# The samples' product of B with x, as sixteen scaled copies per sample on ScalarE

## The chip, the cores and the metric

The kernel runs on one core of a Trainium2 chip. The metric is the device time of one execution in microseconds (us). The kernel before takes 887.42 us, the median of three runs (885.99 to 887.5).

## The reference, cut to what matters

One inference step of a hybrid decoder layer for a prompt of 256 tokens and eight samples of one token each: a combined input projection, three branches (Mamba-2 SSD, sliding window attention, cross-attention into a memory), a gated merge, an output projection and a mixture of 32 experts. The change touches the SSD state of the eight samples, in which a sample's chunk is one token long. Per sample and head that is:

```python
h_new = h * exp(dt * a) + dt * x[:, None] * B[None, :]   # (64, 128) per head, B shared by 8 heads
y     = (h_new * C[None, :]).sum(-1)                      # C shared likewise
```

h_new is returned as s_ssm, y goes on into the branch.

## The kernel before, in words

A sample's state is 32 heads x 64 x 128 numbers, held as a tile HS of 128 partitions x 16 blocks (j) of 128 (n). Two such tiles (HS[0], HS[1]) alternate over the samples, and so do two tiles BB with the sample's row of B (columns 0 to 511, four groups of 128) and of C (512 to 1023) on all partitions. T2 is one scratch tile of 2048 columns; its place is that from which p_ssm, the prompt's state, is stored to memory. XS holds dt times x, EX[:, 1] the decay, and EX[:, 0] takes y: one number per partition, block and sample.

The order of work is written out by hand, for each engine a program of its own, joined by semaphores. Around the change the loop variable i counts the 40 feature tiles of the z and gate projections ("step i"). In a step TensorE makes the matmuls for one tile of 128 features (line 509) and beside them pieces of the attention branches; ScalarE evacuates the bank (line 1305) and takes exponentials; VectorE does maxima, probabilities and copies of turned probabilities. In steps 14 to 38 TensorE has two banks for the feature tiles, so step i waits for the evacuation of step i - 2. Sample b has steps 14 + 3b to 16 + 3b:

- ScalarE, step 14 + 3b, after its evacuations: the sixteen decays of the state, block by block with a scale per partition (line 1481), then state_decayed.
- VectorE, step 14 + 3b (piece 0): T2 = B's row times XS (line 1885), for sample 0 after p_ssm has been stored.
- VectorE, step 15 + 3b (piece 1): state + T2 (line 1889), then state_new.
- VectorE, step 16 + 3b (piece 2): T2 = state times C's row (line 1895), sum over n into EX[:, 0] (line 1896), then sample_y.
- GpSimd: waits for state_new and stores the state (line 1279), waits for sample_y and loads the rows of sample b + 2 (line 1249), waits for the store and loads the state of sample b + 2 (line 1237).
- SyncE loads the projections' weights W (1 MB for two steps, three buffers) and the samples' caches (a ring of two buffers), each when TensorE has used the one before.

Behind the loop VectorE adds y in three small passes (lines 2001 to 2003, samples_done and y_gated), splits Q and weight halves into a high and a low part (line 230), and TensorE begins the branches' projections (line 893). Behind those come the merge and the experts.

Of the kernel before, what the change touches and what calls it, by code (L numbers as in the profile page):

```python
# [8 lines left out]
P = 128  # L9
# [10 lines left out]
STATE = 128  # L20
# [3 lines left out]
XS_T = D_INNER // P  # L24
# [40 lines left out]
ALU = mybir.AluOpType  # L65
ACT = mybir.ActivationFunctionType
AX = mybir.AxisListType
# [58 lines left out]
def build_program(nc, ins, outs):  # L126
    ctx = ExitStack()
    with ctx:
# [37 lines left out]
        def sem(name):  # L166
            if name not in sems:
                sems[name] = ctx.enter_context(nc.semaphore(name))
                counts[name] = 0
            return sems[name]  # L170
# [28 lines left out]
        def done(eng, instruction, name):  # L199

            s = sem(name)
            counts[name] += 1
            instruction.then_inc(s, 1)
            eng.wait_ge(s, counts[name])
# [8 lines left out]
        EX = at("EX").rearrange("p (a j b) -> p a j b", a=2, b=BATCH_S)  # L213
        XS = tiles("XS", BATCH_S)
# [31 lines left out]
        T2 = at("S", 0, 2048)  # L246
        BB = [at("S", 2048, 3072), at("X", 4096, 5120)]
# [1052 lines left out]
        def _(act):  # L1300
            a = nc.scalar
# [47 lines left out]
            for i in range(4):  # L1349
                for mt in range(2):  # L1350
                    b = wait_filled(act, ("mv", i, mt))
                    drains(a.activation(MV[:, mt, CW * i:CW * (i + 1)], b[:, 0:CW], ACT.Copy,
                                        scale=at("ST", 62 + mt, 63 + mt)), ("mv", i, mt))
# [63 lines left out]
            for i in range(42):  # L1417
                if 14 <= i < 22:
# [3 lines left out]
                    for k in range(4):  # L1422
                        p = SMS[u % 2][:, 256 * k:256 * k + width]
# [3 lines left out]
                if 24 <= i < 28:  # L1427
                    h = i - 24
                    act.wait_ge(sem("mem_max"), h + 1)
                    b, p = wait_filled(act, ("ms", h)), SMS[h % 2]  # L1430
# [4 lines left out]
                                 scale=MEM_D ** -0.5, accum_out=at("ST", st + 3, st + 4)).then_inc(sem("exps"), 1)  # L1435
# [19 lines left out]
                if 10 <= i < 14:  # L1455
                    if i == 10:
                        wait_filled(act, ("y", 7))
                    g = i - 10
# [8 lines left out]
                if 17 <= i < 25:  # L1467
                    u = i - 17
                    g, blk = u // 2, u % 2
# [6 lines left out]
                if 14 <= i < 38 and (i - 14) % 3 == 0:  # L1476
                    b_ = (i - 14) // 3
                    act.wait_ge(sem(f"state_in{b_ % 2}"), 16 * (b_ // 2 + 1))
                    for j in range(XS_T):
                        h = HS[b_ % 2][:, j, :]  # L1480
                        last = a.activation(h, h, ACT.Copy, scale=EX[:, 1, j, b_:b_ + 1])  # L1481
                    last.then_inc(sem("state_decayed"), 1)
                if i == 28:
                    wait_drained(act, ("zg", 15))
                    a.activation(at("Z"), at("Z"), ACT.Silu).then_inc(sem("z_active"), 1)
# [3 lines left out]
                if i == 24:  # L1489
# [4 lines left out]
                                 scale=MEM_D ** -0.5, accum_out=at("ST", 34, 35)).then_inc(sem("sexp0"), 1)  # L1494
                    a.activation(SSM[:, MEM:MEM + P], b[:, MEM:MEM + P], ACT.Exp, bias=at("ST", 33, 34),
                                 scale=HD ** -0.5, accum_out=at("ST", 35, 36)).then_inc(sem("sexp1"), 1)
# [13 lines left out]
                if i == 39:  # L1510
# [5 lines left out]
                    for hh in range(2):  # L1516
# [3 lines left out]
                        last = a.activation(dst, src, ACT.Copy)  # L1520
# [15 lines left out]
            for first in (8, 16, 0):  # L1536
                g = G[:, first:first + 8, :]
# [27 lines left out]
            for t, rows in enumerate((P, P, BATCH_S)):  # L1565
                for half in range(2):
# [3 lines left out]
                                        scale=RTOK[0:rows, t:t + 1]), name)  # L1570
# [28 lines left out]
        def _(dve):  # L1599
            v = nc.vector  # L1600

            def link(ins_):
                done(dve, ins_, "vector_chain")
# [11 lines left out]
            for k in range(KT):  # L1615
                last = v.tensor_scalar(MN[:, k, :], MT[:, k, :], vec("gmem", k, k + 1), None, ALU.mult)
# [258 lines left out]

            def sample(b_, piece):
                H = HS[b_ % 2]
                if piece == 0:
                    if b_ == 0:
                        dve.wait_ge(sem("p_ssm_out"), 16)  # L1880
                    dve.wait_ge(sem(f"bb_in{b_ % 2}"), 16 * (b_ // 2 + 1))
                    t2 = T2.rearrange("p (g j n) -> p g j n", g=4, n=STATE)
                    bcast = BB[b_ % 2][:, 0:512].rearrange("p (g n) -> p g n", g=4).unsqueeze(2).to_broadcast([P, 4, 4, STATE])
                    xdt = XS[:, :, b_].rearrange("p (g j) -> p g j", g=4).unsqueeze(3).to_broadcast([P, 4, 4, STATE])
                    link(v.tensor_tensor(t2, bcast, xdt, ALU.mult))
                elif piece == 1:
                    dve.wait_ge(sem("state_decayed"), b_ + 1)
                    h2 = H.rearrange("p j n -> p (j n)")
                    done(dve, v.tensor_tensor(h2, h2, T2, ALU.add), "state_new")
                else:  # L1890
                    t2 = T2.rearrange("p (g j n) -> p g j n", g=4, n=STATE)
                    bcast = BB[b_ % 2][:, 512:1024].rearrange("p (g n) -> p g n", g=4).unsqueeze(2).to_broadcast(
                        [P, 4, 4, STATE])
                    h4 = H.rearrange("p (g j) n -> p g j n", g=4)
                    link(v.tensor_tensor(t2, h4, bcast, ALU.mult))
                    done(dve, v.tensor_reduce(EX[:, 0, :, b_], T2.rearrange("p (j n) -> p j n", n=STATE), AX.X,
                                              ALU.add), "sample_y")

            def branch_lows(first, end):
                for h in range(first, end):  # L1900
# [3 lines left out]
            for i in range(40):  # L1904
# [39 lines left out]
                if i == 14:  # L1944
# [4 lines left out]
                    for g in range(KV):  # L1949
                        own = FOURS[:, g].rearrange("p b (c j h) -> p b c j h", j=2, h=2)  # L1950
                        for j in range(2):
                            q_ = Q[:, 2 * g + j, SEQ:T].unsqueeze(2).unsqueeze(3).to_broadcast([P, 8, 8, 2])
                            last = v.tensor_tensor(own[:, :, :, j, :], q_, eye_half, ALU.mult)
                    done(dve, last, "sample_queries")
                if 14 <= i < 38:
                    sample((i - 14) // 3, (i - 14) % 3)
                if i in (21, 22):
                    part = i - 21
# [391 lines left out]
```

## Time and profile before

| | |
|---|---|
| median of three runs | 887.42 us |
| profiled execution, its own time | 888.5 us |
| its span in the profile | 886.7 us |
| TensorE matmul busy | 820.0 us, 92% |
| VectorE busy | 496.2 us, 56% |
| ScalarE busy | 306.4 us, 35% |
| GpSimd busy | 37.3 us, 4% |

The span is the time from the first to the last instruction in one profiled execution; the busy times are sums over it. Matmuls are pipelined and their ends are modelled, so a busy TensorE is not one at its peak. All times of rows are from that execution, in us from the span's start, where nothing else is said.

### The profile page before, as it was taken

What the parts mean: (1) busy time and instruction counts of PE and PEld (TensorE: products, weight loads), DVE (VectorE), ACT (ScalarE), POOL (GpSimd) and SP (SyncE); (2) the same over time, 40 slices, a digit from 0 to 9 for tenths busy, and PEclk for the clock granted to TensorE, in tenths of its full rate; (3) what the DMA queues carried; (4) which work ended last, traced back from release to release, by engine and by line L of the source; (5) the groups of instructions that cost most, each with busy time, mean ns of one, the idle gap of its engine ahead of it and who ended that gap; (6) DMA issues with size and microseconds to landing.
All of it is one profiled execution on the core that took longest, in us unless ns stands there. A gap on an engine that the chain in (4) does not pass through costs nothing.

```text
span 886.7 us, 14989 instructions
## 1 busy us (share of the span) xinstructions
PE 820.0 (92%) x6196; PEld 666.6 (75%) x6196; DVE 496.2 (56%) x904; ACT 306.4 (35%) x584; POOL 37.3 (4%) x50
## 2 busy tenths in 40 slices
PE   3999999999899999999998899999959999999886
PEld 3899999899777786678765799998946555555443
DVE  4462889584689538897868557576240323213222
ACT  4444446354343333544672735343120010100000
POOL 0000000000101001012111000000000000000000
PEclk9999999999999998999999899999957999999889
DMA  9335455265526348798899495745853999999994
GB/s 374 118 120 220 147 187 191 98 248 198 191 97 215 126 171 280 246 324 281 290 350 387 147 360 195 312 177 207 334 219 150 421 380 422 422 421 422 422 399 192
DMA packets 36399, 231.95 MB, mean 262 GB/s; under 512 B 3920, under 2 KB 4200, under 8 KB 12384
## 3 DMA queue, kind: packets, MB, share of 16 engines
q1 hardware_dynamic: 28512, 199.56, 57.7%
q0 software_dynamic: 7824, 31.51, 10.7%
q8 instruction: 44, 0.72, 0.3%
q14 instruction: 19, 0.16, 0.0%
HBM read 216.72 MB, written 15.37 MB: 262 GB/s over the span
## 4 chain that ended last, share of the span: by engine, by line
PE 65%; DVE 16%; DMA 13%; ACT 3%; issue 2%; SPq 0%; POOL 0%; DVEq 0%; ACTq 0%; POOLq 0%
PE bank L521 15%; PE bank L893 13%; PE bank L509 8%; DMA M<-in_w_exp_down 8%; PE bank L982 6%; PE bank L1000 4%; PE bank L1021 4%; PE bank L560 3%; PE bank L530 2%; DVE at_r L230 2%; PE bank L1031 2%; DMA W<-in_w_in 1%; DVE M L1792 1%; PE bank L593 1%; DMA out_p_ssm<-M 1%
## 5 line engine op out<-in xcount | busy, mean ns | idle before, releaser
L230 DVE TENSOR_TENSOR at_r<-W,at_r 128x1024 fp32r<-128x1024 f32 x100 | 121.2, 1222 | 98.4 <-ACT at_r L1329 65.1
L509 PE MATMUL bank<-HN,W 128*128 128x264 f32 x640 | 156.6, 400 | 3.4 <-DMA W<-in_w_in 3.4
L509 PEld LDWEIGHTS bank<-HN,W 128*128 128x128 f32 x640 | 124.1, 197 | 29.7 <-DMA W<-in_w_in 4.4
L521 PE MATMUL bank<-at_r,at_r 128*128 128x264 f32 (+1 forms) x1152 | 143.0, 286 | 2.2 <-DVE M L1631 2.2
L521 PEld LDWEIGHTS bank<-at_r,at_r 128*128 128x128 f32 x1152 | 141.6, 190 | 3.0 <-DVE at_r L230 2.4
L893 PE MATMUL bank<-at_r,at_r 128*128 128x264 f32 x960 | 123.4, 292 | 5.2 <-DVE at_r L230 5.2
L893 PEld LDWEIGHTS bank<-at_r,at_r 128*128 128x128 f32 x960 | 121.8, 195 | 5.9 <-DVE at_r L230 5.8
L1305 ACT ACTIVATE M<-bank 128x264 f32<-128x264 f32 (+4 forms) x110 | 43.2, 407 | 167.1 <-PE bank L509 86.1
L982 PE MATMUL bank<-M,W 128*128 128x128 f32 (+1 forms) x384 | 74.6, 328 | 3.3 <-DVE M L2156 3.3
L982 PEld LDWEIGHTS bank<-M,W 128*128 128x128 f32 (+1 forms) x384 | 57.0, 204 | 22.4 <-issue 6.2
L1329 ACT ACTIVATE at_r<-W 128x1024 fp32r<-128x1024 f32 x60 | 62.4, 1052 | 17.2 <-PE bank L521 13.2
L1000 PE MATMUL bank<-M,W 128*32 128x256 f32 x1024 | 59.4, 391 | 0.9 <-DVE W L2166 0.9
L1415 ACT ACTIVATE at_r<-W 128x1024 fp32r<-128x1024 f32 x40 | 41.7, 1054 | 52.3 <-DMA W<-in_w_br_ssm 25.2
L1000 PEld LDWEIGHTS bank<-M,W 128*32 128x32 f32 x1024 | 32.8, 113 | 26.3 <-issue 6.3
L1021 PE MATMUL bank<-M,W 128*32 128x512 f32 x256 | 35.7, 703 | 10.8 <-DMA M<-in_w_exp_down 8.7
L2166 DVE COPY W<-bank 128x512 f32<-128x512 f32 x8 | 5.5, 691 | 69.9 <-PE bank L982 69.9
L1031 PE MATMUL bank<-M,W 128*128 128x264 f32 x128 | 37.0, 412 | 3.4 <-DVE W L2187 0.8
L1481 ACT ACTIVATE M<-M 128x128 f32<-128x128 f32 x128 | 38.2, 391 | 2.0 <-DMA M<-in_state_ssm 2.0
L1031 PEld LDWEIGHTS bank<-M,W 128*128 128x128 f32 x128 | 19.8, 188 | 24.5 <-DVE HN L2196 10.9
L2196 DVE TENSOR_TENSOR HN<-HN,bank 128x264 f32<-128x264 f32 x64 | 27.4, 428 | 13.0 <-PE bank L1031 12.4
L1021 PEld LDWEIGHTS bank<-M,W 128*32 128x32 f32 x256 | 9.6, 126 | 29.8 <-issue 20.8
L2177 DVE TENSOR_TENSOR W<-bank,W 128x256 f32<-128x256 f32 x8 | 3.4, 424 | 48.9 <-PE bank L1000 48.9
(329 smaller groups left out, 928.1 us busy)
## 6 DMA issues: line engine op xcount, KB each, us to landing
W<-in_w_in SPq DMA_DIRECT2D x42, 1024.0 KB, 4.9
M<-in_w_exp_gate SPq DMA_DIRECT2D x32, 1024.0 KB, 17.6
M<-in_w_exp_up SPq DMA_DIRECT2D x32, 1024.0 KB, 19.5
M<-in_w_exp_down SPq DMA_DIRECT2D x28, 1024.0 KB, 14.8
W<-in_w_mem_kv SPq DMA_DIRECT2D x8, 1024.0 KB, 7.1
M<-in_mem_kT SPq DMA_DIRECT2D x8, 1024.0 KB, 5.9
M<-in_state_ssm POOLq DMA_DIRECT2D x8, 1024.0 KB, 8.9
out_s_ssm<-M POOLq DMA_DIRECT2D x8, 1024.0 KB, 7.9
```

The lines of the kernel that those rows point to most:

```text
L230: return eng.tensor_tensor(low, x, high.bitcast(F32), ALU.subtract)
L509: mm = pe.matmul(bank[:, 0:n], w[:, k, P * c:P * (c + 1)], x[:, k, 0:n], start=(k == 0), stop=(k == KT - 1))
L521: mm = pe.matmul(bank[:, 0:n], w[:, k, :], x_[:, k, 0:n], start=(k + i == 0), stop=(k == KT - 1 and i == 2))
L893: mm = pe.matmul(bank[:, 0:T], w[:, k, :], x_[:, k, :], start=(first and k + i == 0), stop=(last and k == KT - 1 and i == 2))
L982: mm = pe.matmul(psum[4 + k // 4][:, P * (k % 4):P * (k % 4 + 1)], HTOK[0:rows, t, P * k:P * (k + 1)], ONE[0:rows, t].rearrange("p j s -> ...
L1000: mm = pe.matmul(psum[bank][SLOTS * j:SLOTS * (j + 1), 0:D_FF], HG[:, k, SLOTS * j:SLOTS * (j + 1)], piece(kind, buf, j)[:, k, :], start=( ...
L1021: mm = pe.matmul(psum[2 + half][SLOTS * j:SLOTS * (j + 1), :], ACTT[:, f, SLOTS * j:SLOTS * (j + 1)], piece("down", buf, j)[:, FF_T * half ...
L1031: pe.matmul(psum[6 + m % 2][:, 0:T], DOWNED[:, P * m:P * (m + 1)], BACK, start=True, stop=True).then_inc(sem("tile_filled"), 1)
L1305: drains(a.activation(dst, b[0:rows, 0:n] if src is None else src(b), ACT.Copy), name)
L1329: a.activation(like_raw(w_split(name, c)[0], name), raw_half(name, c), ACT.Copy).then_inc(sem(f"high_ready{c}"), 1)
L1415: a.activation(branch_high(h), branch_raw(h), ACT.Copy).then_inc(sem("branch_rounded"), 1)
L1481: last = a.activation(h, h, ACT.Copy, scale=EX[:, 1, j, b_:b_ + 1])
```

## The change

The product of B's row with XS leaves VectorE. ScalarE makes it in step 15 + 3b, as sixteen copies of a block of 128 columns of B's row, each with the scale XS of the block, into T2, after a wait for p_ssm's store (sample 0) or for the sum of the sample before, which is the last to read T2. It counts state_decayed once more. On VectorE piece 0 is the sum over n for the sample before, piece 1 is empty, and piece 2 is the addition and the product with C. Sample 7's sum comes in a step 38 of its own. GpSimd's program stays as it is; what it waits for (state_new, sample_y) comes in other steps.

```diff
--- before.py
+++ after.py
@@ -1480,6 +1480,17 @@
                         h = HS[b_ % 2][:, j, :]
                         last = a.activation(h, h, ACT.Copy, scale=EX[:, 1, j, b_:b_ + 1])
                     last.then_inc(sem("state_decayed"), 1)
+                if 14 <= i < 38 and (i - 14) % 3 == 1:
+                    b_ = (i - 14) // 3
+                    if b_ == 0:
+                        act.wait_ge(sem("p_ssm_out"), 16)
+                    else:
+                        act.wait_ge(sem("sample_y"), b_)
+                    act.wait_ge(sem(f"bb_in{b_ % 2}"), 16 * (b_ // 2 + 1))
+                    for j in range(XS_T):
+                        row = BB[b_ % 2][:, STATE * (j // 4):STATE * (j // 4 + 1)]
+                        last = a.activation(T2[:, STATE * j:STATE * (j + 1)], row, ACT.Copy, scale=XS[:, j, b_:b_ + 1])
+                    last.then_inc(sem("state_decayed"), 1)
                 if i == 28:
                     wait_drained(act, ("zg", 15))
                     a.activation(at("Z"), at("Z"), ACT.Silu).then_inc(sem("z_active"), 1)
@@ -1875,26 +1886,18 @@
 
             def sample(b_, piece):
                 H = HS[b_ % 2]
-                if piece == 0:
-                    if b_ == 0:
-                        dve.wait_ge(sem("p_ssm_out"), 16)
-                    dve.wait_ge(sem(f"bb_in{b_ % 2}"), 16 * (b_ // 2 + 1))
-                    t2 = T2.rearrange("p (g j n) -> p g j n", g=4, n=STATE)
-                    bcast = BB[b_ % 2][:, 0:512].rearrange("p (g n) -> p g n", g=4).unsqueeze(2).to_broadcast([P, 4, 4, STATE])
-                    xdt = XS[:, :, b_].rearrange("p (g j) -> p g j", g=4).unsqueeze(3).to_broadcast([P, 4, 4, STATE])
-                    link(v.tensor_tensor(t2, bcast, xdt, ALU.mult))
-                elif piece == 1:
-                    dve.wait_ge(sem("state_decayed"), b_ + 1)
+                if piece == 0 and b_:
+                    done(dve, v.tensor_reduce(EX[:, 0, :, b_ - 1], T2.rearrange("p (j n) -> p j n", n=STATE), AX.X,
+                                              ALU.add), "sample_y")
+                elif piece == 2:
+                    dve.wait_ge(sem("state_decayed"), 2 * b_ + 2)
                     h2 = H.rearrange("p j n -> p (j n)")
                     done(dve, v.tensor_tensor(h2, h2, T2, ALU.add), "state_new")
-                else:
                     t2 = T2.rearrange("p (g j n) -> p g j n", g=4, n=STATE)
                     bcast = BB[b_ % 2][:, 512:1024].rearrange("p (g n) -> p g n", g=4).unsqueeze(2).to_broadcast(
                         [P, 4, 4, STATE])
                     h4 = H.rearrange("p (g j) n -> p g j n", g=4)
                     link(v.tensor_tensor(t2, h4, bcast, ALU.mult))
-                    done(dve, v.tensor_reduce(EX[:, 0, :, b_], T2.rearrange("p (j n) -> p j n", n=STATE), AX.X,
-                                              ALU.add), "sample_y")
 
             def branch_lows(first, end):
                 for h in range(first, end):
@@ -1952,7 +1955,7 @@
                             q_ = Q[:, 2 * g + j, SEQ:T].unsqueeze(2).unsqueeze(3).to_broadcast([P, 8, 8, 2])
                             last = v.tensor_tensor(own[:, :, :, j, :], q_, eye_half, ALU.mult)
                     done(dve, last, "sample_queries")
-                if 14 <= i < 38:
+                if 14 <= i < 39:
                     sample((i - 14) // 3, (i - 14) % 3)
                 if i in (21, 22):
                     part = i - 21
```

## Rows read from the trace of the kernel before

**Rows 1.** The page: the span, and each engine's busy time and share.

```profile
span 886.7 us, 14989 instructions
...
PE 820.0 (92%) x6196; PEld 666.6 (75%) x6196; DVE 496.2 (56%) x904; ACT 306.4 (35%) x584; POOL 37.3 (4%) x50
```

**Rows 2.** Lines of VectorE, then of ScalarE, in 324 to 500 us.

```profile
L1889 DVE TENSOR_TENSOR M<-M 128x2048 f32<-128x2048 f32 x8 | 18.3, 2292 | 15.2 <-ACT M L1481 15.1
L1895 DVE TENSOR_TENSOR M<-M 128x2048 f32<-128x2048 f32 x8 | 18.3, 2292 | 0.3
L1885 DVE TENSOR_TENSOR M<-M 128x2048 f32<-128x2048 f32 x8 | 18.3, 2289 | 2.9 <-DMA out_p_ssm<-M 2.8
L1896 DVE TENSOR_REDUCE M<-M 128x16 f32<-128x2048 f32 x8 | 18.3, 2288 | 0.3
...
L1481 ACT ACTIVATE M<-M 128x128 f32<-128x128 f32 x128 | 38.2, 391 | 2.0 <-DMA M<-in_state_ssm 2.0
```

**Rows 3.** By stretch: length, engines' busy us, granted clock, DMA share, GB/s.

```profile
324.00:400.00 76.00, 71.55 (x499) 51.61 (x500) 65.73 (x146) 34.75 (x138) 8.69 (x9) 0.93 0.84 294
...
465.00:486.00 21.00, 16.97 (x111) 11.45 (x100) 16.86 (x7) 6.10 (x20) 1.79 (x2) 0.92 1.01 396
...
500.00:598.00 98.00, 98.00 (x757) 96.96 (x758) 62.03 (x83) 47.69 (x49) 0.00 (x0) 0.97 0.64 240
```

**Rows 4.** The chain that ended last: start us, us, what.

```profile
324.15 10.25 DMA out_p_ssm<-M
...
355.78 2.08 ACT M L1424 x8
...
380.66 1.65 ACT M L1424 x8
...
495.08 4.71 DVE at_r L230 x4
499.83 26.45 PE bank L893 x192
```

**Rows 5.** VectorE in order of time: start us, us, line, operation.

```profile
334.48 2.29 DVE L1885 TENSOR_TENSOR M<-M 128x2048 f32<-128x2048 f32 x1 [2.77 <-DMA out_p_ssm<-M]
...
348.86 2.29 DVE L1896 TENSOR_REDUCE M<-M 128x16 f32<-128x2048 f32 x1
...
374.34 2.29 DVE L1896 TENSOR_REDUCE M<-M 128x16 f32<-128x2048 f32 x1
...
395.46 2.29 DVE L1896 TENSOR_REDUCE M<-M 128x16 f32<-128x2048 f32 x1
...
489.65 0.29 DVE L2001 TENSOR_TENSOR M<-M 128x128 f32<-128x128 f32 x1
...
495.08 2.29 DVE L230 TENSOR_TENSOR at_r<-M,at_r 128x2048 fp32r<-128x2048 f32 x1 [4.49 <-ACT at_r L1506]
```

**Rows 6.** ScalarE in order of time, the same columns.

```profile
330.87 4.77 ACT L1481 ACTIVATE M<-M 128x128 f32<-128x128 f32 x16
...
450.35 0.88 ACT L1305 ACTIVATE M<-bank 128x264 f32<-128x264 f32 x2 [1.55 <-PE bank L509]
...
477.79 4.78 ACT L1481 ACTIVATE M<-M 128x128 f32<-128x128 f32 x16 [1.97 <-DMA M<-in_state_ssm]
484.49 0.39 ACT L1305 ACTIVATE M<-bank 128x264 f32<-128x264 f32 x1 [1.92 <-PE bank L509]
```

**Rows 7.** TensorE in order of time, the wait at 429.94 us.

```profile
429.94 1.97 PE L728 MATMUL bank<-M 128*128 128x256 f32 x8 [1.33 <-ACT M L1305]
```

**Rows 8.** GpSimd in order of time: issues of the state's transfers.

```profile
451.63 1.16 POOL L1279 DMA_DIRECT2D out_s_ssm<-M  x1 [11.48 <-DVE M L1889]
...
461.17 1.17 POOL L1237 DMA_DIRECT2D M<-in_state_ssm  x1
```

**Rows 9.** Issue to landing: in_state_ssm's loads, then out_s_ssm's stores.

```profile
DMA to landing us min/median/max: 6.8/8.9/16.6
...
DMA to landing us min/median/max: 6.1/7.9/17.3
```

## The prediction

> **What bounds the kernel now.** I read the page first: the span and the busy shares [rows 1]. TensorE is busy for 92% of the span and ScalarE for 35%, so over the whole program ScalarE looks like the place with room. A share over the span doesn't decide it, though. The change touches steps 14 to 38 of the z/gate loop, so I asked next what the edited lines cost there [rows 2]. VectorE makes four passes of 2048 elements per sample, each about 2.29 us (lines 1885, 1889, 1895, 1896), 32 passes or 73 us. ScalarE makes 128 decays, 38.2 us by the busy column. VectorE waited 15.1 us for those decays in line 1889, so there it is not VectorE alone that sets the pace.
>
> The third view is the table by stretches [rows 3]. In 324 to 400 us VectorE is busy for 65.7 of 76 us and the chain of waits runs over it: it starts with the store of p_ssm and goes on through the passes of sample 0 and ScalarE's exponentials [rows 4, 5]. In 465 to 486 us the DMA engines are full (share 1.01, 396 GB/s). From 500 to 598 us TensorE is busy all the time and the projections of the branches follow one another; what reaches 499.83 us late reaches the end late. The loads behind that point are released by TensorE's own progress, so I take a shift at 499.83 as passed on one for one.
>
> The fourth view is the order of time on each engine around 450 to 500 us, where the sample loop ends [rows 5, 6, 8, 9].
>
> **The change, part by part.**
>
> 1. *Removed:* eight passes of line 1885, 8 x 2.289 = 18.3 us of VectorE [rows 2].
>
> 2. *Added:* 128 scaled copies on ScalarE. The nearest row is the decays: the same instruction, shape and kind of scale. Sixteen are issued in 4.77 us (the timeline's merged piece), though the mean of one is 391 ns, since they overlap [rows 2, 6]. So 8 x 4.77 = 38.2 us more on ScalarE. Bounds: 16 x 298 ns = 4.77 us below, 16 x 391 ns = 6.26 us above. I take 4.77, as the neighbour does precisely this.
>
> 3. *Moved at the start.* VectorE now stands in step 14 until p_ssm's store has landed (2.77 us idle, then 2.29 us of pass) [rows 5]. After the change ScalarE waits for that store, in step 15. It lands at 334.40, and ScalarE is in the decays of sample 0 until 335.64 [rows 4, 6], so the wait costs nothing. Queued behind it are the evacuations of the z/gate banks, and they would have paid if the store were over 3 us later (decays, exponentials and evacuation come first). Walking it: decays end 335.6; exponentials of step 15 2.08 + 0.1 (as the chain has them for another step of that width [rows 4]), evacuation 0.4, so 338.2; sixteen copies to 343.0; add and multiply on VectorE 2 x 2.33, to 347.6. Before, step 16 ended at 348.86 + 2.29 = 351.15 [rows 5]. Gain: 3.6 us.
>
> 4. *The loop in 350 to 400 us.* A new circle arises between the engines, since both scaled sets of a sample lie between VectorE's max of one step and its add two steps on. Its length: from the end of the multiply over turning, probabilities and max to the exponentials 355.78 - 351.15 = 4.6 [rows 4] (before, the reduction stood ahead of these, now behind the max); ScalarE 2.2 + 0.6 evacuations + 4.8 decays + 1.65 + 0.7 + 4.8 copies = 14.7; add and multiply 4.7. Sum 24.0 us for three steps. Before, three steps took 376.63 - 351.15 = 25.5 and then 397.75 - 376.63 = 21.1 [rows 5]. After two rounds the end is at 347.6 + 48.0 = 395.6 against 397.75. So the 18.3 us taken from VectorE don't make the loop shorter: ScalarE's 4.8 us per sample stand in the same circle. What remains is the head start, 2 to 3.6 us.
>
> 5. *Steps 24 to 36.* The copies stand before the exponentials of the samples' scores (step 24), before the SiLU of Z (step 28), and behind the evacuations of their own step. TensorE already waited 1.33 us for an evacuation at 429.94 [rows 7]. I take 1.8 us of the head start as lost here (bounds 0 and 3.6) and 1.8 as kept, down to 465 us.
>
> 6. *The last samples.* Three things come late. (a) The reduction, which releases POOL's loads, is one step later, and the add too, which releases the store. Sample 5: ScalarE evacuates step 30 at 450.35 + 0.88 [rows 6]; less 1.8 that is 449.4, copies until 454.2, add until 456.5. Its store is issued 456.6 instead of 451.63, 5.0 us later [rows 8]. POOL then stands at the wait for that store (a store has taken 6.1 to 17.3 us [rows 9]; I take 11) with the load of sample 7 queued behind it; this is issued at some 468 us instead of 461.17. (b) That load took 16.6 us before, 6.8 is the shortest of the eight [rows 8, 9]. Bounds: 474.8 and 484.6. I take 13, nearer to its own row, since the DMA engines stay full but POOL's store of sample 6 also moves back from it: 481, not 477.79, when the decays began before [rows 6]. (c) Behind the decays of sample 7 (to 486) there is now an evacuation (0.4) and sixteen copies (4.8): 491.2. Then add, multiply, reduction 3 x 2.32 and three small passes of 0.29 with their gaps, 0.9 [rows 5]: 499.1. Then the splitting of Q and of two half chunks, 4.71 us [rows 4]: 503.8, and TensorE begins the branches at 503.9 instead of 499.83. Before, VectorE had been idle 4.49 us ahead of that splitting [rows 5]; this slack is used up.
>
> So the sum at 499.83: +4.0 us. In it are already the 1.8 us kept. TensorE's granted clock was 0.92 on the mean of 465 to 486, where it also stood idle [rows 3], that is, part of the time at 1.2 and not 2.4 GHz; with other gaps this can take or give some 1.5 us.
>
> 7. *Semaphores.* Doubling the counts of state_decayed and an extra step (38) with one reduction cost nothing by themselves: the reduction is in the 3 x 2.32 above. The final wait for samples_done of SP, ahead of the first expert load, stood far behind 499 us, and stays there.
>
> The profiled execution took 888.5 us (span 886.7), 1.1 above the median 887.42. 888.5 + 4.0 = 892.5; less 1.1 is 891.4 us.
>
> **A rule of the skill on (b).** The eight state loads took 6.8 to 16.6 us, and the longest is the one issued into SP's densest loads [rows 8, 9]. The Trainium skill, "DMA: Bandwidth & Descriptors", Queues, rings and completion order, says that a DMA engine goes round between the queue rows it has work for, a packet at a time. By that rule POOL's transfers can't pass SP's, and a load moved deeper into them is stretched at least as much as before; the spread in the rows agrees with it. It speaks against the change: with 16.6 us in (b) the sum would be +7.6, without any stretching +0.6.
>
> **Rivals.**
>
> *Washed out (no change).* The load of sample 7 lands by 477.8 as before. Then copies follow the evacuation of step 36 (484.49 [rows 6], less 1.8): 482.7 + 0.4 + 4.8 = 487.9; + 7.0 + 0.9 + 4.7 = 500.5, +0.6 us: 888.0. For it: stores took 7.9 in the median. Against: the DMA engines are full there.
>
> *Faster.* The whole head start of 3.6 us reaches the end. Its place is the wait of TensorE for the last pass. Step 36 would be evacuated at 480.9 and all after it come 1.8 us earlier than in the case before, 498.7; without the lower clock of 465 to 486 us (0.92 over 21 us, 1.7 at most) 497.0, so -1.1 to -2.8, and with the whole head start -3.6: 886.3 to 883.8, I take 884.6. It decides if sample 7's state is there by 476 us. For it: 18.3 us leave the engine that the chain of waits goes over in 330 to 380. Against: the circle of point 4.
>
> *Late state stalls the evacuations.* The load takes 16.6 us from 470: 486.6. ScalarE stands at it in step 35 with the evacuations of steps 36 and 37 queued behind. The ring has two banks, TensorE can't begin step 38 before step 36 is evacuated (491.8) and the copies end 496.6; 509.2 for the branches: +9.4, and up to +12 with a clock that falls: 897 to 900. For it: 17.3 us for one store and 16.6 for this load. Against: it was issued before 462, when SP's ring loads were denser.
>
> *The copies cost 6.26 us, not 4.77.* Then point 4 gives 27 us a round, the head start is gone by 400 us (+2), and the end is at about +8: 895. Against it are 128 rows of the same form.
>
> **How the numbers follow.** Forecast (+2 to +8) 0.48; late state or dear copies (+8 to +13) 0.12; washed out 0.22; faster 0.18. The likeliest gives 891.4, its own range 889.5 to 895.5. For 8 in 10 I reach to 884.5 below (most of the faster case) and 899 above. A measurement of this kernel tells 0.2%, 1.8 us, from no change. Slower than that 0.59, same 0.21, faster 0.20.
>
> **What would show it.** In the profile after: four passes per sample become three, at 2.29; sixteen copies in 4.77 us; no idle time of VectorE for out_p_ssm; step 18's matmuls some 3 us earlier; VectorE waiting for the copies in line of the add, more than 15.1 us in all; the store of sample 5 about 5 us later; first matmul of the branches near 504. I am wrong if that matmul comes before 500, or if TensorE in 340 to 440 gains much more than 4 us, because then the circle of point 4 isn't closed; or if time appears behind 504 us that was not there.

## The result, and the profile after

| | before | after |
|---|---|---|
| median of 12 runs each, side by side | 886.74 us (882.62 to 889.16) | 891.59 us (889.94 to 893.38) |
| ratio, with its 95% interval | | 1.0053 (1.0042 to 1.0064) |
| profiled execution, its own time | 888.5 us | 893.38 us |
| its span | 886.7 us | 891.6 us |

The change makes the kernel 4.8 us slower, more than the 1.8 us (0.2%) below which the prediction counted a difference as none. 891.4 us had been predicted.

The page of after, against [rows 1]: VectorE gave up 18.0 us, ScalarE took 36.8 us more.

```profile
span 891.6 us, 15111 instructions
...
PE 815.6 (91%) x6196; PEld 662.2 (74%) x6196; DVE 478.2 (54%) x896; ACT 343.2 (38%) x712; POOL 37.3 (4%) x50
```

The groups of lines of after in 322 to 504 us, against [rows 2]: busy us and mean ns of one, then idle time ahead and what ended it.

```profile
L1895 DVE TENSOR_TENSOR M<-M 128x2048 f32<-128x2048 f32 x8 | 18.3, 2292 | 40.7 <-ACT M L1492 40.7
L1900 DVE TENSOR_TENSOR M<-M 128x2048 f32<-128x2048 f32 x8 | 18.3, 2291 | 0.3
L1890 DVE TENSOR_REDUCE M<-M 128x16 f32<-128x2048 f32 x8 | 18.3, 2285 | 0.2
...
L1481 ACT ACTIVATE M<-M 128x128 f32<-128x128 f32 x128 | 38.2, 392 | 9.1 <-DMA M<-in_state_ssm 9.1
L1492 ACT ACTIVATE M<-M 128x128 f32<-128x128 f32 x128 | 38.2, 393 | 0.0
```

Three passes per sample are left on VectorE, at 2.29 us. The copies cost what the decays cost. The wait ahead of the addition rose from 15.1 to 40.7 us: VectorE lost 18.3 us of work and got 25.6 us more of waiting in this one place.

The stretches of after, against [rows 3]:

```profile
324.00:400.00 76.00, 71.19 (x540) 51.13 (x539) 57.24 (x140) 51.24 (x196) 8.54 (x9) 0.98 0.83 287
465.00:486.00 21.00, 16.41 (x105) 11.23 (x104) 6.87 (x3) 7.39 (x26) 2.33 (x2) 1.00 1.00 385
500.00:598.00 98.00, 94.18 (x724) 93.14 (x725) 63.42 (x83) 45.29 (x45) 0.00 (x0) 0.95 0.64 240
```

TensorE does no more in 324 to 400 us than before (71.2 against 71.6 us busy). The hole is in the last stretch: 3.8 us of idle time where there was none. The chain that ended last shows what filled it, against [rows 4]. Pieces of under 1 us are left out (short issues, an evacuation of 0.27, VectorE's three small passes of 0.30 each):

```profile
452.34 2.30 DVE M L1895
455.08 12.32 DMA out_s_ssm<-M
467.80 13.47 DMA M<-in_state_ssm
481.29 1.61 ACT M L1481 x6
483.06 3.01 ACT M L1481 x10
486.35 1.50 ACT M L1492 x6
488.00 3.03 ACT M L1492 x10
491.12 2.30 DVE M L1895
493.45 2.30 DVE M L1900
495.77 2.30 DVE M L1890
499.07 2.93 DVE at_r L230 x2
502.41 1.37 DVE at_r L230 x2
503.82 26.47 PE bank L893 x192
```

From the addition of sample 5 to the branches it is one thread of state: store 5, load 7, decays 7, copies 7, three passes, splitting. Three single rows of after show the waits along it, of GpSimd (against [rows 8]), ScalarE (against [rows 6]) and TensorE:

```profile
467.80 1.17 POOL L1237 DMA_DIRECT2D M<-in_state_ssm  x1 [7.66 <-DMA out_s_ssm<-M]
```

```profile
481.29 4.78 ACT L1481 ACTIVATE M<-M 128x128 f32<-128x128 f32 x16 [8.92 <-DMA M<-in_state_ssm]
```

```profile
503.82 6.44 PE L893 MATMUL bank<-at_r,at_r 128*128 128x264 f32 x28 [7.99 <-DVE at_r L230]
```

Before, the load was issued without a wait for the store: store 5 had taken only 7.9 us, and GpSimd's last wait was the one ahead of the sample's rows (460.60 us), for the sum of sample 5. ScalarE waited 1.97 us for the state, and TensorE 3.19 us for the first split operand.

One thing must be set right before the two traces are laid side by side. Step 15's matmuls, ahead of all that the change touches, begin at 329.93 us before and at 327.96 after: the clock from the span's start already differs by 1.97 us, and in the profiles of the experiments the same place lies at 328.1 to 332.6. From here on, distances are therefore taken from step 15's matmuls, or from step 30's. They stay those of one execution per kernel: from the first matmul of the branches to the end of the span, which no version changes, the 14 profiles have 384.1 to 387.8 us. Where two versions' times are compared, the medians and ratios decide.

### The profile page after: what moved, and what is told of

Same layout as the page of the kernel before. It is cut to its first block, busy times and chain, and to the rows that moved or that the text cites. A ratio compares the mean times of both kernels' runs of the same rounds, so it can differ in the third digit from the quotient of the medians.

```text
span 891.6 us, 15111 instructions
## 1 busy us (share of the span) xinstructions
PE 815.6 (91%) x6196; PEld 662.2 (74%) x6196; DVE 478.2 (54%) x896; ACT 343.2 (38%) x712; POOL 37.3 (4%) x50
## 3 DMA queue, kind: packets, MB, share of 16 engines
q0 software_dynamic: 7824, 31.51, 10.7%
## 4 chain that ended last, share of the span: by engine, by line
PE 63%; DVE 16%; DMA 13%; ACT 6%; issue 2%; SPq 0%; DVEq 0%; POOL 0%; ACTq 0%; POOLq 0%
PE bank L521 15%; PE bank L893 13%; DMA M<-in_w_exp_down 8%; PE bank L509 6%; PE bank L982 5%; PE bank L1000 4%; PE bank L1021 4%; PE bank L560 3%; PE bank L530 2%; ACT M L1492 2%; PE bank L1031 2%; DVE at_r L230 2%; DMA M<-in_state_ssm 2%; DMA out_s_ssm<-M 1%; DVE M L1895 1%
## 5 line engine op out<-in xcount | busy, mean ns | idle before, releaser
L509 PE MATMUL bank<-HN,W 128*128 128x264 f32 x640 | 153.5, 394 | 4.9 <-DMA W<-in_w_in 2.5
L509 PEld LDWEIGHTS bank<-HN,W 128*128 128x128 f32 x640 | 121.9, 193 | 30.6 <-issue 5.5
L893 PEld LDWEIGHTS bank<-at_r,at_r 128*128 128x128 f32 x960 | 121.8, 195 | 10.7 <-DVE at_r L230 10.7
L982 PEld LDWEIGHTS bank<-M,W 128*128 128x128 f32 (+1 forms) x384 | 57.0, 204 | 22.4 <-issue 6.2
L1000 PEld LDWEIGHTS bank<-M,W 128*32 128x32 f32 x1024 | 32.8, 113 | 26.3 <-issue 6.3
L1021 PE MATMUL bank<-M,W 128*32 128x512 f32 x256 | 35.4, 698 | 11.6 <-DMA M<-in_w_exp_down 9.5
L1481 ACT ACTIVATE M<-M 128x128 f32<-128x128 f32 x128 | 38.2, 392 | 9.1 <-DMA M<-in_state_ssm 9.1
L1895 DVE TENSOR_TENSOR M<-M 128x2048 f32<-128x2048 f32 x8 | 18.3, 2292 | 40.7 <-ACT M L1492 40.7
L1492 ACT ACTIVATE M<-M 128x128 f32<-128x128 f32 x128 | 38.2, 393 | 0.0
L2199 DVE TENSOR_TENSOR HN<-HN,bank 128x264 f32<-128x264 f32 x64 | 27.4, 429 | 12.9 <-PE bank L1031 12.4
```

What stands on the lines that cost most here:

```text
L509: mm = pe.matmul(bank[:, 0:n], w[:, k, P * c:P * (c + 1)], x[:, k, 0:n], start=(k == 0), stop=(k == KT - 1))
L893: mm = pe.matmul(bank[:, 0:T], w[:, k, :], x_[:, k, :], start=(first and k + i == 0), stop=(last and k == KT - 1 and i == 2))
L982: mm = pe.matmul(psum[4 + k // 4][:, P * (k % 4):P * (k % 4 + 1)], HTOK[0:rows, t, P * k:P * (k + 1)], ONE[0:rows, t].rearrange("p j s -> ...
L1000: mm = pe.matmul(psum[bank][SLOTS * j:SLOTS * (j + 1), 0:D_FF], HG[:, k, SLOTS * j:SLOTS * (j + 1)], piece(kind, buf, j)[:, k, :], start=( ...
L1021: mm = pe.matmul(psum[2 + half][SLOTS * j:SLOTS * (j + 1), :], ACTT[:, f, SLOTS * j:SLOTS * (j + 1)], piece("down", buf, j)[:, FF_T * half ...
L1492: last = a.activation(T2[:, STATE * j:STATE * (j + 1)], row, ACT.Copy, scale=XS[:, j, b_:b_ + 1])
```

## The experiments

Two theories stood at the beginning. **The tail:** the loss is made by the last samples, by copies of 7 in series behind a late state and by a load of 7 that is late because the add of 5 is. **The load on ScalarE:** 38 us more work on it delays evacuations and exponentials everywhere. Later the question was what the move costs in the loop, and what order of the passes would be best.

Each was run 5 to 12 times beside the kernel before; the ratio compares the two. First what was measured, in one table, since each trace is read in the same places. Distances in us: from step 15's matmuls to step 18's and to the first matmul of the branches; from step 30's matmuls to the issue of load 6, of store 5, of load 7, and to the decays of sample 7.

| kernel | median (kernel before beside it) | ratio, 95% | step 18 | branches | load 6 | store 5 | load 7 | decays 7 |
|---|---|---|---|---|---|---|---|---|
| before | 886.74 | | 31.2 | 169.9 | -7.6 | 5.0 | 14.6 | 31.2 |
| after | 891.59 (886.74) | 1.0053 (1.0042 to 1.0064) | 27.9 | 175.9 | -0.1 | 12.1 | 24.9 | 38.4 |
| v7 | 887.45 (886.72) | 1.0004 (0.9991 to 1.0017) | 27.0 | 170.4 | 0.0 | 12.1 | 24.9 | 37.8 |
| v57 | 883.88 (886.72) | 0.9967 (0.9952 to 0.9982) | 28.0 | 168.5 | -0.1 | 5.1 | 22.2 | 35.9 |
| sumnow | 903.4 (886.72) | 1.0192 (1.0177 to 1.0207) | 30.3 | 187.3 | 0.0 | 12.1 | 24.7 | 38.2 |
| idlecp | 886.95 (886.72) | 1.0000 (0.999 to 1.001) | 31.7 | 171.4 | -8.1 | 5.1 | 15.9 | 30.2 |
| v5 | 890.63 (887.65) | 1.0033 (1.002 to 1.0046) | 27.8 | 174.5 | 0.1 | 5.1 | 22.4 | 36.9 |
| v1to7 | 883.86 (887.65) | 0.9954 (0.9941 to 0.9967) | 28.0 | 167.8 | -8.1 | 5.1 | 16.2 | 30.1 |
| late0 | 884.99 (887.65) | 0.9967 (0.9954 to 0.998) | 29.3 | 168.9 | -8.1 | 5.0 | 15.5 | 30.5 |
| v4to7 | 890.37 (887.65) | 1.0026 (1.001 to 1.0042) | 28.0 | 174.7 | -11.8 | 5.1 | 14.8 | 29.8 |
| v4to7m | 883.81 (886.46) | 0.9965 (0.995 to 0.998) | 27.7 | 168.3 | -6.0 | 5.1 | 19.6 | 33.9 |
| v45m | 888.37 (886.46) | 1.0013 (0.9999 to 1.0026) | 28.0 | 169.7 | -5.9 | 5.1 | 18.9 | 32.1 |
| order | 878.38 (886.46) | 0.9904 (0.9882 to 0.9927) | 25.3 | 162.5 | -4.7 | 5.1 | 19.2 | 32.2 |
| order022 | 884.37 (887.29) | 0.9970 (0.996 to 0.9981) | 29.1 | 169.1 | -7.6 | 5.0 | 17.2 | 32.0 |

**v7: sample 7's product back on VectorE.**

```diff
-                if 14 <= i < 38 and (i - 14) % 3 == 1:
+                if 14 <= i < 38 and (i - 14) % 3 == 1 and (i - 14) // 3 not in ON_VECTOR:
# on VectorE, ON_VECTOR = (7,): as in before, product in piece 0, addition in piece 1, piece 2 has the other two
```

> The kernel after, but for sample 7 alone the product of B with x is made on VectorE as before (product in step 35, add in 36, product with C and sum in 37). Theory, tail: the sixteen copies of the last sample stand in series behind its decays, and nothing hides them; without them the branches begin some 5 us earlier, about 499 on the after's clock, and the time is 886.5 to 887.5, level with before. Rival, load all along: the 38 us more on ScalarE cost a little in every step; one sample's share is an eighth of 4.9, and the time is 890.5 to 891.5.

Measured: 887.45 us, 4.1 below after. From the decays of 7 to the branches it took 17.6 us (485.44 to 503.03) instead of 22.5. Load 7 is issued at the same distance (24.9 us) and the decays begin only 0.6 us earlier; the series behind them is shorter. That is term (c).

**v57: samples 5 and 7 on VectorE.** The same edit with ON_VECTOR = (5, 7).

> As the last, with samples 5 and 7 on VectorE. Theory, tail: sample 5's add no longer waits for copies, its store is issued about 5 us earlier and with it the load of sample 7's state; together with the copies of 7 gone the whole loss is gone and part of the head start shows: 883.5 to 886. Rival, load all along: two eighths of the loss, 890 to 891.

Measured: 883.88 us, another 3.6 us, and below the kernel before. The store of 5 is issued 7.0 us earlier, the load of 7 only 2.7: from issue to landing the store took 16.7 us instead of v7's 12.4.

**sumnow: the sum not carried to the next step.** It tests whether load 7 was late for the carried sum. (The loop over samples ends with step 37 again.)

```diff
-                if piece == 0 and b_:
-                    done(dve, v.tensor_reduce(EX[:, 0, :, b_ - 1], ..., AX.X, ALU.add), "sample_y")
-                elif piece == 2:
+                if piece == 2:
...
                     link(v.tensor_tensor(t2, h4, bcast, ALU.mult))
+                    done(dve, v.tensor_reduce(EX[:, 0, :, b_], ..., AX.X, ALU.add), "sample_y")
```

> The kernel after, but the sum over n follows the product with C in the same step (no sum carried over, no step 38). Theory, tail: the load of sample 7 is held by the store of sample 5, not by the sum, so the end of the loop moves by under 1 us: 890.5 to 892.5; the early part may lose up to 2 us, since the sum stands before VectorE's max again. Rival, late sum: if it is the sum carried over that holds the loads, this undoes the loss, 887 to 888.5.

A miss by both theories: 903.4 us, 11.8 slower than after. Load 7 came where it had come (24.7 us), so its gate is not the sum. What both had overlooked stands in VectorE's order of time:

```profile
341.48 2.29 DVE L1892 TENSOR_TENSOR M<-M 128x2048 f32<-128x2048 f32 x1 [1.64 <-ACT M L1492]
343.80 2.29 DVE L1897 TENSOR_TENSOR M<-M 128x2048 f32<-128x2048 f32 x1
346.13 2.29 DVE L1898 TENSOR_REDUCE M<-M 128x16 f32<-128x2048 f32 x1
```

Three passes stand in a row behind the wait for ScalarE and ahead of the turning, probabilities and max that let ScalarE go on. In after the third comes behind the max and so outside the circle of step 4 of the prediction; here it is back in. Step 30 is 11.6 us later against step 15 than in after, which is five sums of 2.3 us, one for each of the samples 0 to 4. The circle is closed and sets the pace up to step 30.

**idlecp: the kernel before, with the load and without the data.** Twenty-one copies of 39 columns per sample on ScalarE (4.67 us for sample 0's, where the sixteen real ones take 4.77) in the places of the real ones, into unused columns; nothing waits for them but the next twenty-one.

```diff
+                if 14 <= i < 38 and (i - 14) % 3 == 1:
+                    ...
+                    for k in range(21):
+                        last = a.activation(at("X", 5504 + 39 * k, ...), ones[:, 0:39], ACT.Copy, scale=XS[:, 0, b_:b_ + 1])
```

> The kernel before, with 21 idle copies of 39 columns on ScalarE in step 15 + 3b, where the change puts its sixteen (4 to 4.8 us), into a place that nobody reads; VectorE's four passes and all waits as before. Theory, tail (the data path is what costs): ScalarE's time by itself delays only evacuations and exponentials, 887 to 889. Rival, load all along: nearly the whole loss without the change's data path, 890.5 to 892.

Measured: 886.95 us, ratio 1.0000. ScalarE's busy time rose to 342.1 us, nearly as in after (343.2). So the second theory falls: in the order of passes of before, this much work costs nothing on ScalarE as long as nobody waits for it. What costs in after is that VectorE does.

**v5: sample 5 alone on VectorE.**

> The kernel after with sample 5 alone on VectorE; the copies of 7 stay on ScalarE. Theory, tail: the store of sample 5 and with it the load of sample 7's state is issued some 5 us earlier, the copies of 7 still stand in series: 886.5 to 888.5, that is 3 to 5 less than after and 3 to 4 more than with 5 and 7. Rival, the copies of 7 are the whole loss: 890.5 to 892.

A miss: 890.63 us, by the ratios 0.20% or 1.8 us below after, inside the rival's range (which named the copies of 7 as the whole loss; v57 against v7, 3.6 us, speaks against that). Load 7 is 22.4 us behind step 30, 2.5 us earlier than in after and nowhere near before's 14.6. GpSimd's order of time in v5:

```profile
435.03 1.17 POOL L1280 DMA_DIRECT2D out_s_ssm<-M  x1 [6.33 <-DVE M L1924]
...
444.44 1.16 POOL L1238 DMA_DIRECT2D M<-in_state_ssm  x1 [3.74 <-DMA out_s_ssm<-M]
449.39 1.16 POOL L1280 DMA_DIRECT2D out_s_ssm<-M  x1 [3.79 <-DVE M L1918]
...
466.73 1.17 POOL L1238 DMA_DIRECT2D M<-in_state_ssm  x1 [7.81 <-DMA out_s_ssm<-M]
```

Store 5 is early, but load 6 went out only 5 us ahead of it, because store 4 was late. The store then took 16.9 us from issue to landing. My theory named store 5 as the cause; it is a chain of transfers, store 4, load 6, store 5, load 7.

**v1to7: all but sample 0 on VectorE.** If the chain is the cause, then load 6 goes out in time and with it everything.

> Only sample 0 has its product on ScalarE, samples 1 to 7 as before. Theory: the wait for the store of p_ssm leaves VectorE, a head start of 3 to 3.6 us at step 18, and no tail is added. If the head start lasts, 883.5 to 885.5; if the DMA engines, full in 450 to 486 us, eat it, 886 to 887.

Measured: 883.86 us. The same two transfers in v1to7:

```profile
434.16 1.16 POOL L1238 DMA_DIRECT2D M<-in_state_ssm  x1 [1.12 <-DMA out_s_ssm<-M]
447.34 1.16 POOL L1280 DMA_DIRECT2D out_s_ssm<-M  x1 [12.03 <-DVE M L1918]
458.44 1.17 POOL L1238 DMA_DIRECT2D M<-in_state_ssm  x1 [1.57 <-DMA out_s_ssm<-M]
```

13.2 us between load 6 and store 5, and the store lands after 10.7 us; in v5 they are 5.0 us apart, and it takes 16.9. Store 5 in the traces of the others, by its distance from load 6 and its time from issue to landing: 5.1 us apart 16.7 (v57), 9.7 to 11.1 apart 13.5 to 14.1 (order, v4to7m, v45m), 12.1 to 13.1 apart 7.9 to 12.4 (before, after, v7, sumnow, idlecp, late0, order022), 16.9 apart 9.3 (v4to7). So store 5 took longer, by and large, the nearer it was issued behind load 6.

That is not a rule for every store: in v4to7 store 4 was issued 3.0 us behind load 5 and took 6.6 us. The difference between these two cases is how long the load ahead takes. Load 5 took 6.9 us there, while load 6 in v5 took 14.4 (9.4 in v1to7) and was under way for another 9.4 us when store 5 was issued; the store landed 7.4 us behind it. Store 6, issued in all 14 traces with load 7 still under way, landed 5.9 to 7.3 us behind that load each time. I read from this that a store stands behind a load of GpSimd's that is still under way; no run changed only this distance, and the spread of 7.9 to 12.4 us at equal distance stays unexplained.

**late0: the kernel before with sample 0's product one step later.** It has nothing of the change but the place of the wait for p_ssm's store.

```diff
-                if piece == 0:
+                if piece == (1 if b_ == 0 else 0):
                     if b_ == 0:
                         dve.wait_ge(sem("p_ssm_out"), 16)
```

> The kernel before with one move: VectorE makes sample 0's product in step 15, right before the add, and so does not stand at the store of p_ssm in step 14. No work moves to ScalarE. Theory: the early gain of the change is this wait alone; step 16 ends 2 to 3 us earlier, and the time is within 1 us of that with only sample 0 on ScalarE. Rival, relief: the gain comes from the pass taken off VectorE, and this gives 886 to 887.5.

Measured: 884.99 us, 2.7 below the kernel before, 1.1 above v1to7. At step 18 it has 2.0 of the 3.2 us of v1to7, in the medians 2.7 of 3.8, but at step 30 only 1.4 of 3.8. So a good part of the head start comes from the wait that no longer holds VectorE in step 14, without any work moved to ScalarE. The two ratios' intervals overlap, so what the move itself adds for sample 0 isn't settled.

**v4to7: samples 0 to 3 on ScalarE, 4 to 7 on VectorE.**

> Samples 0 to 3 on ScalarE, 4 to 7 on VectorE. Theory, tail: all that costs lies in samples 5 and 7, so this is level with 5 and 7 on VectorE, 883 to 885.5. Rival, load: half the copies cost half the loss, but for the tail: 886 to 888.

A miss: 890.37 us. At the seam two passes meet in step 26, the carried sum of 3 and the product of 4:

```profile
418.48 2.29 DVE L1893 TENSOR_REDUCE M<-M 128x16 f32<-128x2048 f32 x1
...
420.80 2.29 DVE L1915 TENSOR_TENSOR M<-M 128x2048 f32<-128x2048 f32 x1
```

and TensorE waits behind them, for a turned operand and then for an evacuation:

```profile
426.64 0.63 PE L720 MATMUL bank<-M 128*128 128x128 f32 x4 [1.38 <-DVE M L1881]
...
429.43 3.75 PE L729 MATMUL bank<-M 128*128 128x256 f32 x8 [2.17 <-ACT M L1306]
```

Step 28's matmuls took 5.01 us instead of 3.72, with a granted clock of 0.74 in 433 to 438 us. Step 30 is 5.3 us later than in after.

**v4to7m: the same with sample 4's product in step 27,** one pass per step at the seam.

```diff
+                    first = b_ > 0 and b_ - 1 not in ON_VECTOR
-                    if piece == 0:
+                    if piece == (1 if first else 0):
```

> As with samples 4 to 7 on VectorE, but sample 4's product is made in step 27, right before its add, and not in step 26 behind the sum carried over from sample 3. Theory: the stall of 3.8 us at step 28 came from two passes meeting in step 26; it goes, the load of sample 7 is issued about 15 us after the matmuls of step 30 as before (after: 24.9), and the time is 883 to 886. Rival, sample 0 to 3 on ScalarE cost by themselves: 888 or more.

Measured: 883.81 us; by the ratios 0.61% or 5.4 us below v4to7. The pass at the seam was the cause of v4to7's loss. Load 7 came 19.6 us behind step 30 and not 15; the time was hit for a partly wrong reason.

**v45m: only 4 and 5 on VectorE, 6 and 7 on ScalarE.** The chain of transfers is shortened, the copies of 7 stay.

> Samples 4 and 5 on VectorE (4 as in the last), 6 and 7 on ScalarE. Theory, chain of state transfers: the load of sample 7 is late because the store of 4 and the load of 6 ahead of it are late too, and not only the store of 5; with 4 and 5 early it is issued some 15 to 17 us after the matmuls of step 30 (with 5 alone 22.4, after 24.9). The copies of 7 still stand in series, 22.5 us from the start of the decays of 7 to the branches. So the branches begin 3 to 6 us earlier than after: 885.5 to 888.5. Rival, the full DMA engines alone set the landing: issue and landing as with 5 alone, 890 to 891.

Measured: 888.37 us, by the ratios 0.40% or 3.5 us below after, with 7 still on ScalarE. So the chain counts; load 7 came 18.9 us behind step 30, later than the 15 to 17 expected. From the decays of 7 to the branches 22.6 us (475.96 to 498.58), as in after (22.53), v5 (22.53) and sumnow (22.54), against 17.59 and 17.60 in v7 and v57, whose last product is on VectorE. Four kernels against two: (c) costs 4.9 us where the last sample sets the start of the branches.

**order: after's sequence of passes, all four on VectorE.** The sum of the sample before in step 14 + 3b, product and addition in 15 + 3b, product with C in 16 + 3b: one, two, one pass. Nothing on ScalarE but the decays. Two things differ from after, and not one as the expectation has it: the engine of the product, and the step of the addition, which in after stands in 16 + 3b, behind the copies.

```diff
-                elif piece == 2:
-                    dve.wait_ge(sem("state_decayed"), 2 * b_ + 2)
+                elif piece == 1:
+                    ...                                    # sample 0: p_ssm_out
+                    link(v.tensor_tensor(t2, bcast, xdt, ALU.mult))
+                    dve.wait_ge(sem("state_decayed"), b_ + 1)
                     h2 = H.rearrange("p j n -> p (j n)")
                     done(dve, v.tensor_tensor(h2, h2, T2, ALU.add), "state_new")
+                elif piece == 2:
```

> No work on ScalarE: VectorE makes all four passes, in the order of after (sum of the sample before in step 14 + 3b, product and add in 15 + 3b, product with C in 16 + 3b, last sum in step 38). Theory: the order gives the head start at the store of p_ssm and takes the sum out of the circle, and the move to ScalarE is what cost: 883.5 to 886. Rival, the late sum holds the loads: 888 or more.

Better than both theories had it: 878.38 us, ratio 0.9904 (0.9882 to 0.9927), 0.96% below the kernel before and 13.2 us below after. Sample 0's first three passes, then the group of the additions in 320 to 500 us:

```profile
335.29 2.29 DVE L1888 TENSOR_TENSOR M<-M 128x2048 f32<-128x2048 f32 x1
337.62 2.29 DVE L1891 TENSOR_TENSOR M<-M 128x2048 f32<-128x2048 f32 x1
...
343.95 2.29 DVE L1897 TENSOR_TENSOR M<-M 128x2048 f32<-128x2048 f32 x1
```

```profile
L1891 DVE TENSOR_TENSOR M<-M 128x2048 f32<-128x2048 f32 x8 | 18.3, 2292 | 13.1 <-ACT M L1481 12.9
```

VectorE works 18 us more than in after and waits 27.8 us less ahead of the addition. Step 18 comes 2.6 us earlier than in after, step 30 5.1 us, the branches 13.4 us. How much of this belongs to the engine and how much to the addition one step earlier (store 5 is issued 5.1 and not 12.1 us behind step 30) was not split; a version with product, addition and product with C together in 16 + 3b on VectorE would tell.

**order022: the same without carrying the sum:** nothing in 14 + 3b, two passes each in 15 + 3b and 16 + 3b.

> The kernel before with one move, for all samples: the product of B with x is made in step 15 + 3b, right before the add; the sum stays behind the product with C in step 16 + 3b. VectorE's passes by step are then 0, 2, 2 (before 1, 1, 2; in the order of after without ScalarE's work 1, 2, 1, which took 878.4). Theory, even load: what made that version fast is that no step has a wait or two passes more than its neighbour, so carrying the sum is worth most of it: 883 to 886 here, as with sample 0 alone moved (885.0). Rival, the moved product is the whole gain: 878 to 880.

Measured: 884.37 us, ratio 0.9970. Against order's 0.9904 that is 0.66%, 5.9 us, for one pass that stands a step earlier than need be. It is level with late0 (0.9967), where only sample 0 goes so and the others one, one, two: with the sum where before has it, where the product stands is worth nothing more once sample 0 doesn't wait.

## Why the prediction was right, point by point

*Steps 1 and 2, removed and added.* Right: 18.3 us off VectorE, sixteen copies in 4.77 us, mean 393 against the decays' 392 ns. The rival with dear copies is out. Its 27 us a round was also reckoned wrong: copies of 6.26 us add 1.5 to the 24.0, which is 25.5.

*Step 3, the head start.* Right in size: step 18's matmuls 3.3 us nearer to step 15's, 3.6 predicted. Its source is partly another: late0 gets 2.0 of it by moving the wait, and the pass behind it, one step on VectorE.

*Step 4, the circle.* Right. Predicted were 24.0 us for each of two rounds. The end of the multiply went from 345.40 to 371.24 and 394.31 us, 25.8 and 23.1, 48.9 in all. sumnow shows the circle by lengthening it, order by taking the copies out. I didn't see that another order of the passes, with nothing moved, was worth more than the move: order is 13.2 us below after.

*Step 5, 1.8 us kept.* Right: aligned at step 15, step 30 is 1.7 us earlier. Until step 26 it was 3.4.

*Step 6 (a), the load of 7.* The issue was predicted for 468 us and came at 467.80, its landing for 481 and 481.29. On the path that was right; the terms were less so. The store was taken at 11 us and took 12.3 from issue to landing. (Before, it had taken 7.9, and the load was let go by the sum.) I also had it 5 us late because the add is late, and that is true (455.08 against 451.63, or 12.1 against 5.0 behind step 30). v5 shows that it isn't enough: with the store back at 5.1, the load gained only 2.5 us, because load 6 was late as well. That the sum of the sample before releases GpSimd a step later stood in the prediction as a second cause; in the trace of after GpSimd's last wait is for the store, and sumnow left load 7 where it was (24.7 against 24.9).

*(b), the load's duration.* Taken 13, measured 13.5 us, but the reason given for 13 failed, and so this term was met by luck. The store of sample 6 did not move back from the load: it was issued 6.6 us behind it before and 1.9 us in after. The load also ran in full DMA engines (share 1.00, 385 GB/s in 465 to 486 us). From what the Trainium skill, "DMA: Bandwidth & Descriptors", Queues, rings and completion order, says of the turns between queue rows, the prediction had concluded that a load deeper in SyncE's would be stretched at least as much as before. That conclusion goes beyond the rule, and here it is wrong: 13.5 against 16.6 us, though the loads of SyncE's queue took 78% of the DMA engines' time while it was under way (467.8 to 481.3 us) and 68% before (461 to 478 us). The rule itself is not isolated by any run.

What goes with the load's duration in the traces is something the prediction left out, the 0.5 MB of rows (line 1249) that GpSimd issues ahead of it. The load took 16.6 us when issued 0.6 us behind them (before), 15.0 at 0.8 (v4to7), 13.9 to 14.9 at 1.5 to 2.1 (late0, idlecp, v1to7) and 12.8 to 14.5 at 3.2 to 8.4 (all others; after: 8.2). No run changed that distance alone.

*(c), the series behind the state.* Right, row for row: copies from 486.25, addition at 491.12 (predicted 491.2), third pass at 495.77, splitting at 499.07 (499.1), branches at 503.82 (503.9).

*What was off.* That 891.59 lies so near to 891.4 is partly luck. The start of the sum, 887.42, was 0.7 us above the median of 12 (886.74), and the added time, +4.0, was 0.85 below the 4.85 measured. The sum was also made by the clock from the span's start. By it the branches began 4.0 us later, precisely as predicted.

Measured from step 15 they began 5.96 us later (175.86 against 169.90), since the trace of after was ahead by 1.97 us before the change began. So the term of the late state was mis-sized: aligned, the decays of 7 began 5.5 us later, not 3.2. Of the 2.3 us, 1.3 are the store (12.3 for 11), 0.5 the load (13.5 for 13) and 0.4 the store's issue (5.4 us later, not 5.0). The medians, 4.85 us apart, lie between 4.0 and 5.96. Behind the branches the profile has 0.9 us more, which is within the scatter of 384.1 to 387.8 us there.

*The rivals.* Washed out would have needed the state at 477.8, it came at 481.3. Faster would have needed it at 476. The stall of the evacuations did occur, small: step 38's matmuls at 486.49 us waited 2.40 us for ScalarE and took 5.30 instead of 3.8 with a granted clock of 0.71, but that lay beside the longer thread. In v7, where the thread is shorter, TensorE waited 4.70 us for the splitting and in before, late0, order, order022, idlecp, v1to7, v4to7 and v4to7m 3.19. In these eight the thread no longer sets the start: the chain that ended last goes from TensorE's matmuls of step 38 over their evacuation and ScalarE's copy of Q to the splitting, in before as follows (pieces of under 1 us left out).

```profile
485.44 7.33 PE bank L509 x32
...
493.08 1.91 ACT at_r L1506
...
495.08 4.71 DVE at_r L230 x4
```

*What stays open.* Against order, after loses 5.1 us up to step 30 and 8.3 behind it; this was not split between the engine of the product and the step of the addition. v4to7m and v45m have load 6 six and not eight us ahead of step 30; the spacing goes with the longer store, but no run changed that alone.

## What to carry to other kernels

Before work is moved to an engine that looks idle, draw the circle between the two engines for one step: some 37 us of work that nobody waited for cost nothing there, while 38 us with a wait behind it made the kernel 4.8 us slower, and 13 us slower than a version with all passes on one engine. Count full passes per step and see behind what each stands: one, two, one was 5.9 us faster than none, two, two, and one pass too many at a seam cost 5.4 us. A store and the next load into the same buffer are a chain over all samples; look how far back it has become late before you mend its last link.

## What the runs showed that was not expected

The store of sample 5 (1 MB, from GpSimd) took 7.9 to 12.4 us when it was issued 12 to 13 us behind GpSimd's load of 1 MB, and 16.7 to 16.9 us when it was issued 5 us behind, so that issuing it 7 us earlier brought its end forward by only 2.5 us (v5 against after). In the second case the load was still under way for 9 us.

The version with all four passes on VectorE was not looked for when the study began; it is 0.96% faster than the kernel before. In its loop TensorE waits once over 1 us for another engine (2.82 us at 353.73), and from 423 to 477 us the chain that ended last doesn't touch VectorE and goes over two transfers (pieces of under 1 us left out; from 448 us):

```profile
448.40 1.02 PE bank L777 x16
449.81 11.46 DMA W<-in_w_in
461.32 5.52 PE bank L509 x16
466.83 1.02 PE bank L777 x16
467.87 9.16 DMA M<-in_mem_v
```

So in this stretch the chain hangs on the weights and the memory's values. That is not new in order: in before it doesn't touch VectorE from 429.94 to 479.17 us either and goes over a load of W of 13.24 us. What order gains (6.8 us at step 30, 7.4 at the branches) is nearly all gained before that. That these loads are the next bound is read from the chain; no run tested it.
